# Later branch weight loads in GpSimd's order, and turns ahead of values in two banks in the last head

### What is the reference?

```python
h = rms_norm(x, ln1)
rq, rk, rv, rg, aq, ak, av, gr, ga = split(h @ w_in)
# retention: 8 heads, chunks of 128 tokens, state carried from chunk to chunk
ro, new_ret = retention_scan(rotary(rq), rotary(rk) * 64**-0.5, rv, 0, log_gamma)
ret_out = silu(rg) * group_norm(ro) * gn_g
# attention: 3 groups (window, dilation) = (128,1), (512,4), (2048,16), 4 heads each
p_g = softmax(q_g @ k_g.T * 128**-0.5 + bias_g);  out_g = p_g @ v_g
att_out = sum_g alpha_g * out_g          # alpha: softmax over the groups' denominators
mixed = sigmoid(gr) * (ret_out @ w_rb) + sigmoid(ga) * (att_out @ w_ab)
x = x + mixed @ w_o                      # then the MLP, an embedding gate, a last norm
```

### What was edited?

GpSimd issues the first branch gate weights and the attention branch weight (`load_t1(0)`, `wab`) one chunk later, and behind the additions of that chunk. In the loop of attention, GpSimd's additions for chunk 1 move from steps 85 and 87 to steps 90 and 92, and its loads of retention weights 2 to 5 from step 84 to step 88; the scalings of head 3 begin at step 86. In head 3 TensorE turns the probabilities of step s ahead of the values of step s - 1, into bank 5 for even and bank 3 for odd steps.

```diff
@@ -393,6 +393,9 @@
         n = 16 * h + i - NPR
         return 20 * (n // 16) + n % 16 if n >= 0 else None
 
+    def turn_bank(u):
+        return 3 if u >= 60 and u % 2 else 5
+
     def value_step(s):
 
         x_ = s - 20 - LAG
@@ -482,6 +485,7 @@
     rst = [sm[:, 128 * i:128 * i + 112] for i in range(2)]
     SEQ = [0, 1, 2, 3, 4, 5, 16] + list(range(6, 16))
     EARLY = {80: (0, 0), 82: (0, 1), 85: (1, 0), 87: (1, 1)}
+    EARLY_ADD = {80: (0, 0), 82: (0, 1), 90: (1, 0), 92: (1, 1)}
     NCH = 17
     c_mk, c_g8, c_stp, c_sts, c_ss = [board.line("c_" + n) for n in ("mk", "g8", "stp", "sts", "ss")]
     kt_in = board.line("kt_in")
@@ -646,14 +650,15 @@
         ends = [("pte", u)]
         if x_ < 4:
             ends.append(("pte", 20 * h + 16 + x_))
-        claim(5, *ends)
+        b = turn_bank(u)
+        claim(b, *ends)
         pe.wait_ge(*at("scl", u))
         for c in range(0, segs(u)[1], 128):
-            i = T.transpose(out=bankbf(5)[:, c:c + 128], in_=probs(u)[:, c:c + 128], identity=identb)
+            i = T.transpose(out=bankbf(b)[:, c:c + 128], in_=probs(u)[:, c:c + 128], identity=identb)
         if x_ < 4:
             pe.wait_ge(*at("scl", 20 * h + 16 + x_))
             for c in range(0, 512, 128):
-                i = T.transpose(out=bankbf(5)[:, 512 + c:640 + c], in_=probs(20 * h + 16 + x_)[:, c:c + 128], identity=identb)
+                i = T.transpose(out=bankbf(b)[:, 512 + c:640 + c], in_=probs(20 * h + 16 + x_)[:, c:c + 128], identity=identb)
         i.then_inc(*pe_pt("pt", u))
 
     def pe_values(h, x_):
@@ -856,11 +861,14 @@
         pe_scores(0)
         pe_scores(1)
         for s in range(NIT):
+            h, x_ = value_step(s)
+            if h == 3 and x_ < 16:
+                pe_turn(h, x_)
             h, x_ = value_step(s - 1)
             if h is not None:
                 pe_values(h, x_)
             h, x_ = value_step(s)
-            if h is not None and x_ < 16:
+            if h is not None and h < 3 and x_ < 16:
                 pe_turn(h, x_)
             if s + 2 < NU:
                 pe_scores(s + 2)
@@ -1372,11 +1380,11 @@
             dve.wait_ge(*at("pv", u - 2))
         elif h:
             dve.wait_ge(*at("pv", 20 * (h - 1) + 14 + x_))
-        V.tensor_copy(out=pT[x_ % 2][:, 0:n], in_=bankbf(5)[:, 0:n]).then_inc(*dve_pt("pte", u))
+        V.tensor_copy(out=pT[x_ % 2][:, 0:n], in_=bankbf(turn_bank(u))[:, 0:n]).then_inc(*dve_pt("pte", u))
         if x_ < 4:
             if h:
                 dve.wait_ge(*at("av", h - 1, 3))
-            V.tensor_copy(out=pTw[:, 512 * x_:512 * (x_ + 1)], in_=bankbf(5)[:, 512:1024]).then_inc(*dve_pt("pte", u + 16))
+            V.tensor_copy(out=pTw[:, 512 * x_:512 * (x_ + 1)], in_=bankbf(turn_bank(u))[:, 512:1024]).then_inc(*dve_pt("pte", u + 16))
 
     def dve_att(h, blk):
         dve.wait_ge(*at("av", h, blk))
@@ -1757,8 +1765,8 @@
                 pool_scale(20 * h + x_)
                 if x_ < 4:
                     pool_scale(20 * h + x_ + 16)
-            if s in EARLY:
-                c, j = EARLY[s]
+            if s in EARLY_ADD:
+                c, j = EARLY_ADD[s]
                 pool_ret_add(c, c, j)
             for it in EXTRA[s]:
                 if it[0] == "k2" or it[:2] == ("v", 2):
@@ -1775,7 +1783,7 @@
             if s == 75:
                 pool.wait_ge(*at("g", *qk_item(79)))
                 load_ret(1)
-            if s == 84:
+            if s == 88:
                 pool.wait_ge(*at("wsi", 3))
                 for j in range(2, 6):
                     load_ret(j)
@@ -1789,14 +1797,14 @@
                 s = rst[i % 2]
                 pool.wait_ge(*at("t3", c))
                 G.tensor_tensor(out=s[:, 80:88], in0=s[:, 72:80], in1=nhalf, op=ALU.pow).then_inc(*pool_rs("pow", c))
-            if c == 16:
+            if m is not None:
+                pool_ret_add(m, i + 2, 0)
+                pool_ret_add(m, i + 2, 1)
+            if p == 16:
                 pool.wait_ge(*at("out", 16))
                 pool.wait_ge(*at("sto"))
                 load_t1(0)
                 G.dma_start(out=wab, in_=w_ab[:, :].rearrange("p (k n) -> p k n", k=4)).then_inc(*c_wab("wab", by=16))
-            if m is not None:
-                pool_ret_add(m, i + 2, 0)
-                pool_ret_add(m, i + 2, 1)
         load_t1(1)
         pool_ret_gate(15, NCH - 1)
         load_t1(2)
```

### What did one profiled run look like?

How to read it: one execution, slowest core, us unless ns; L and a number is a source line. 1 busy time by engine, 2 the same in 40 slices (tenths; PEclk the granted TensorE clock), 3 DMA queues, 4 the chain that set the end, 5 groups by cost and what they waited for, 6 DMA issues and landing times.

```text
span 1569.4 us, 26415 instructions; the slowest of 8 cores (1552.0 to 1569.4 us)
## 1 busy us (share of the span) xinstructions
PE 1440.7 (92%) x8887; PEld 772.7 (49%) x8887; DVE 832.5 (53%) x1549; ACT 581.9 (37%) x1273; POOL 283.2 (18%) x348
## 2 busy tenths in 40 slices
PE   5999988989559997998999997999999999999997
PEld 2445554556345543444555554554554554554443
DVE  2134436777544463554434444646556556656776
ACT  4554335555204544666222223530220220120664
POOL 2112204233261343444000001200000000000111
PEclk9999998999759998999999998999999999999999
DMA  9442242331382225111722015468999999971122
GB/s 222 119 102 88 91 92 53 66 67 39 80 135 77 64 62 104 31 31 29 175 41 55 1 29 147 97 119 134 152 175 157 176 161 153 167 138 53 55 81 81
DMA packets 60186, 152.91 MB, mean 97 GB/s; under 512 B 14164, under 2 KB 35801, under 8 KB 54936
## 3 DMA queue, kind: packets, MB, share of 16 engines
q0 software_dynamic: 8352, 43.52, 19.2%
q10 hardware_dynamic: 1540, 44.00, 14.4%
q1 hardware_dynamic: 50164, 63.71, 14.1%
HBM read 173.70 MB, written 65.01 MB: 152 GB/s over the span
## 4 chain that ended last, share of the span: by engine, by line
PE 79%; DMA 5%; DVE 5%; issue 4%; ACT 3%; SPq 2%; POOL 1%; DVEq 0%; ACTq 0%; POOLq 0%
PE psum L288 71%; DMA xt<-x 1%; PE psum L683 1%; SPq L1911 1%; DMA xr<-x 1%; DVE smq L1424 1%; DMA wscr<-ml 1%; ACT x2T L1267 1%; DVE sc L1354 1%; DMA lscr<-stT 1%; PE psum L631 1%; PE psum L652 1%; PE psum L810 1%; DMA ml<-lscr 1%; PE psum L717 1%
## 5 line engine op out<-in xcount | busy, mean ns | idle before, releaser
L288 PE MATMUL psum<-wm,rT 128*128 128x512 bf16 (+1 forms) x1088 | 240.7, 380 | 0.1
L288 PE MATMUL psum<-h2T,wm 128*128 128x411 bf16 (+1 forms) x1280 | 224.3, 337 | 1.1 <-ACT h2T L1223 1.1
L1603 DVE TENSOR_TENSOR xb<-psum,xb 128x512 f32<-128x512 f32 (+1 forms) x272 | 185.7, 689 | 44.9 <-DVE xb L1603 27.9
L1246 ACT ACTIVATE rl<-psum 128x411 f32<-128x411 f32 (+1 forms) x160 | 82.0, 513 | 317.5 <-PE psum L288 317.4
L288 PE MATMUL psum<-wr,hT 128*128 128x512 bf16 x768 | 187.1, 391 | 0.7 <-DVE rt L1669 0.7
L288 PEld LDWEIGHTS psum<-h2T,wm 128*128 128x128 bf16 x1280 | 123.9, 97 | 101.0 <-issue 3.7
L288 PEld LDWEIGHTS psum<-wm,rT 128*128 128x128 bf16 (+1 forms) x1088 | 104.6, 97 | 127.4 <-issue 5.5
L1612 DVE TENSOR_TENSOR rT<-psum,rl 128x411 bf16<-128x411 f32 (+1 forms) x160 | 93.7, 586 | 132.4 <-ACT rl L1246 132.4
L288 PE MATMUL psum<-hT,wqk 128*128 128x512 bf16 x640 | 154.2, 386 | 2.6 <-ACT q0T L1076 2.6
L288 PE MATMUL psum<-hT,t1w 128*128 128x411 bf16 (+1 forms) x640 | 119.2, 340 | 0.0
L288 PEld LDWEIGHTS psum<-wr,hT 128*128 128x128 bf16 x768 | 72.7, 101 | 80.4 <-issue 10.1
(11 more groups left out here) (212 smaller groups left out, 1942.1 us busy)
## 6 DMA issues: line engine op xcount, KB each, us to landing
ks<-ck ACTq DMA_DIRECT2D x16, 1023.5 KB, 39.1
vs<-cv ACTq DMA_DIRECT2D x16, 1023.5 KB, 32.4
wm<-w_up POOLq DMA_DIRECT2D x8, 1024.0 KB, 41.8
wm<-w_dn POOLq DMA_DIRECT2D x8, 1024.0 KB, 30.1
y<-xb SPq DMA_DIRECT2D x16, 512.0 KB, 2.7
kt<-rk SPq DMA_DIRECT2D x17, 432.0 KB, 3.4
xr<-x SPq DMA_DIRECT2D x14, 512.0 KB, 3.9
wr<-w_ret POOLq DMA_DIRECT2D x6, 1024.0 KB, 18.2
```

The source lines that it names most:

```text
L288: ins = T.matmul(out, lhsT=l, rhs=r, start=(i == 0), stop=(i == n - 1))
L1246: A.activation(out=rl[nu % 4][:, 0:w], in_=ps[:, nu % 4, 0:w], func=AF.Relu).then_inc(*act_up("rl", j, fi, bi))
L1603: V.tensor_tensor(out=xv, in0=ps[0:rows, bank_of["dn", j, t, hf], :], in1=xv, op=ALU.add).then_inc(*dve_dn("dadd", j, t, hf))
```

### What were the times without the change?

| what | us |
|---|---|
| median of 3 runs | 1568.17 (1564.68 to 1570.65) |
| the profiled execution | 1570.41, span of its slowest core 1569.4 |
| spans of the eight cores | 1552.0 to 1569.4 |
| TensorE busy | 1440.7 (92%) |
| GpSimd busy | 283.2 (18%) |
| retention weights wr, 1024 KB each, issue to landing | 18.2 (median of 6) |
| branch gate weights t1w, issue to landing | 4.6 to 16.9, median 5.4 |

### Did it help?

The kernel now needs 0.87% less time.

The changed kernel takes 1553.42 us (median of 4 runs, 1552.89 to 1555.44) against 1567.24 us (4 runs, 1564.68 to 1570.65): a ratio of 0.9913, 95% interval 0.9891 to 0.9935, so 13.8 us less at the medians. Some executions on these chips, of several kernels, ran with a lower granted clock on one die or both; every comparison leaves them out, and kernels of which many runs were such are given by their ratio or by single runs.

A forecast was written before the change was run, and what follows sets the result against it. Where the change acts, waits on GpSimd and copies bound the chain, and TensorE bounds what follows. Gains of 12.5 us in retention and 12 us kept in the last head, summed as 24 of 1568.2 us, gave 1544 us, range 1536 to 1556.

The forecast's parts named there:

- its two terms, 12.5 and 12 us: Retention between chunks 16 and 7: gate-product wait and low clock, 12.5 us; last head: TensorE following GpSimd, 12 us kept.
- The branch loads: Retention, chunks 16 to 7: issued a chunk later, 9.9 us gate-product wait and about 2.7 us of low clock go.
- The last head: Last head: with turns ahead in two banks, TensorE follows GpSimd at 1.1 to 1.3 us per step; 12 us kept.
- a gain of about 15 us: Last head: scalings end at 457 to 460 us, values at 460 to 463 instead of about 476.2 us.
- The price of the late loads: First projections: four retention weights issued some 7 us later, landing a median 18.2 us after issue, may cost 1 to 4 us.
- The strongest way to end slower: Later weights share DMA with mask and sample values, last 20 us or more late; about 1577 us; chance of slower 0.03.

### Why was the prediction right in one term and wrong in the other?

The time, 1553.4 us, lies in the range of 1536 to 1556 us, and it fell as forecast; but only 13.8 of the 24 us came. Nearly all of them come from issuing the branch weights later: with that alone the kernel took 1553.79 us. That the range held is in part luck: of its two terms, 12.5 and 12 us, the first came, and the second, at the 4.5 us that it measured, is hidden in the time of the slowest core.

**The branch loads: right, and they are the measured gain.** The forecast was 9.9 us of TensorE's wait for GpSimd's gate product, and 2.7 us for the low clock behind it. With the later branch loads alone the kernel took 1553.79 us, as with the whole change (1553.42 us), and retention (from the end of the last head's values to the first branch gate projection, median of the eight cores) fell from 258.1 to 245.9 us. The wait is gone, and the granted clock from 616 to 626 us, behind the idle stretch, went from 0.73 to 1.00, the level of 2.4 GHz. The mechanism was the one read from the waits: GpSimd stood 11.7 us on a store that only the loads right behind it had to wait for, and the gate product that TensorE needed stood behind those loads.

**The last head: TensorE can follow GpSimd, but it did not get the chance.** The forecast was that TensorE would follow GpSimd's scalings at 1.1 to 1.3 us a step, end at 460 to 463 us (29 to 32 us behind the turn of the group weights, which stood at 430.8 us), and that 12 us would be kept. The scalings now end 24.9 us after that turn instead of 29.4 us. With the sample tokens' scores of this head left out, the values ended 26.6 us after the turn, 2.2 us behind the last scaling: so the order of turns and values does what was forecast. In the changed kernel, though, the head took 41.6 us instead of 46.1 us on the median core: 4.5 us. (The end read for the values before, 476.2 us, leaves out the third group's last products, which end at 477.1 us; nothing hangs on it.) In the time of the slowest core even these 4.5 us can't be told from noise, because the cores reach that turn anywhere between 419.6 and 430.4 us in the trace after. Averaged over all cores of four runs each, the spans are 1545.2 us with the whole change and 1547.8 us with the branch loads alone; single runs lie between 1543.4 and 1550.2 us, so this doesn't settle it either.

**The step that failed: "a gain of about 15 us", which took TensorE and GpSimd for the only two engines in the sum.** VectorE and the DMA engines were left out. Two walls stood there.
- VectorE's product of sample queries and keys, which reads two SBUF operands, took 15.04 us instead of 1.38 us beside GpSimd's denser stream, and the copies of turned probabilities waited behind it. With one wait added to GpSimd's stream, for VectorE's sample scores, it took 0.68 to 1.16 us; with GpSimd's additions and weight loads of the attention loop back in their old places, 1.37 to 1.38 us. With the products left out, an operation of 16 columns waited 13.74 us in their place. The trace before had a sign of it: in heads 0 to 2 the longest of these products took 3.64, 4.87 and 2.89 us on the slowest core, and others 0.68 us. The Trainium skill, "SBUF — State Buffer", section "SBUF: two separate sides", says that VectorE operations with two SBUF inputs and GpSimd operations that read SBUF share one port pair, locked for a whole instruction. The trace agrees that they exclude each other (GpSimd's scaling behind the product took 1.48 us instead of 1.03 us); but one GpSimd instruction here is 1.03 us, and the wait passed over a dozen of them.
- The last sample keys landed 28 to 36 us after the four 1 MB weight loads began to be issued, in every kernel in which VectorE was seen to wait for them, whether their own issue stood 4 or 20 us behind the loads'. The change issues these loads 5.9 us later (6.26 instead of 0.40 us after the turn of the group weights), and the keys come later with them: the last of their packets ended 33.1 us after the turn before the change and 36.3 us with it (medians of the cores). Before the change that was 4.8 to 8.3 us before VectorE began on them, so nothing waited; but a head that ends 29 to 32 us after the turn would have needed them sooner than they came even then. With GpSimd's added wait VectorE's product was short, and the head still took 42.0 us, with 9.6 to 12.8 us of waiting for keys. With the wait added and the loads behind the scalings, the head took 30.0 us and there was no such wait; but TensorE then waited 19.3 us for the weights of retention on the slowest core, and the kernel took 1568.66 us in one run. So some 28 us of transfers, which both the keys and the first chunk of retention need, appear to bound the two stretches together.

In the changed kernel the two walls end close together: VectorE waited 0.7 to 2.4 us for keys on four cores, and on the other four the last of their packets ended 0.9 to 1.7 us before it began on them. That is why taking away the first wall alone gained little: the head and retention together take 288.1 us in the changed kernel, 288.9 us with GpSimd's added wait, 286.0 us with its old order in attention and 285.6 us without the sample scores.

**The price of the late loads: looked for in the wrong place.** The forecast had the first projections wait 1 to 4 us for weights. TensorE waited for no weights there; the sample keys, 2 KB in their last transfer, paid.

**The strongest way to end slower** was that the late weights would collide in the DMA engines with the mask and the sample values, and that TensorE would wait at a low clock. The DMA engines did take back much of the gain of the head, but through the sample keys. A loss did not come of it: the keys still landed early enough for the head to end 4.5 us sooner than before.

How firm the wall of the transfers is: leaving out all sample scores of the head gained 15 us in the head over the change (26.6 us) and lost 12.7 us in retention (259.0 us), where the wait for the same keys then stood.

### What carries over to other kernels?

When an engine in program order waits for something that only its next instruction needs, moving this instruction behind the work that others need can be worth the whole wait and the clock lost behind it, as it was here (12.2 of 12.6 us). Before counting on a stage to speed up, list every engine that it passes through and what each has in order there: here VectorE had sample scores between the copies, and these needed transfers that stood beside 4 MB of weights. Before moving a load, look which small transfers share the DMA engines with it, when they land and how long they then lie unused: here they had 4.8 to 8.3 us to spare, and the head was to end at least 13 us sooner.

### What did the runs show of the hardware?

- A VectorE operation with two SBUF operands could stand 15.04 us beside a stream of GpSimd operations of 1.03 to 1.28 us, and its size didn't matter (15.04 us for 128x512 and 13.74 us for 128x16, which took 0.68 and 0.18 us elsewhere). Operations with one SBUF operand, or with one in PSUM, went on beside GpSimd: 0.69 us for the sum of 128x512, and 0.69 us for the rotation from PSUM.
- What decides when such an operation gets in wasn't settled. Those that stood for 13 us or more got in as the last scaling of GpSimd's run began, and a wait added to GpSimd's stream brought that point forward, though the product was through before GpSimd paused. But in the same kernel a later product took 1.30 us in the middle of nine scalings in a row. And with a copy added ahead of it, the product asked 0.52 to 0.85 us ahead of GpSimd's next start on six cores and took 14.5 to 14.8 us. So the end of a run isn't always needed, and asking early isn't always enough.
- When the product did get in between two scalings, it was GpSimd's next scaling that took longer, 1.48 us instead of 1.03 us in the kernels before and after.
- 0.52 MB of sample queries and keys took some 4 us alone, and came among the last beside 4.19 MB issued 4 to 20 us ahead of them from another queue. They are 1075 packets of some 0.5 KB, the loads 576 of some 7.3 KB; with GpSimd's added wait, on core 7 from 446 to 466 us, their queue moved 31 to 45 KB in each 4 us beside 512 to 672 KB of the loads.
